# Bias table row built later on VectorE, and bias products ahead of all score products in a run

## What was changed

VectorE's piece `2` moves from the third place of its order to the place behind the first two `u` pieces. In TensorE's program, a run of consecutive `s` letters is now one call: first the bias products of all near steps in the run, each with `start=True` in its bank, and then the score products of all steps in the run, each step signalled as its products are issued. Before, each step did its score products, then its bias products, and then signalled.

```diff
--- before.py
+++ after.py
@@ -1,3 +1,4 @@
+import itertools
 import math
 from contextlib import ExitStack
 
@@ -90,7 +91,7 @@
         "ceeeeSgeeeeceooMoeeceegeeeLRcyoooyccyccycccccGGGGGGGGGGGGGGGGGGGGQQNNGGGGQQNNGGGGGGGGGGGGQQNNGGGGQQNNGGGGGGGGGGGGGGQQNGGNGGGGQQNGGNGGGGGGGGQ"
         "QNGGNGGGGGGGGQZQZ"),
     "dve": (
-        "012vvqgvvqguuq6v8vu34q7vvu5uuuuuuuuuuuuygqyyyrlodgsmrlofFdTsmfFMCCCqCqrloTdVsmfqFyrloTdAUsmgfFqAUAyUAUTgyrlodsmfyFrlodgTsmfFMCCCqCrlogdTsVmf"
+        "01vvqgvvqguu2q6v8vu34q7vvu5uuuuuuuuuuuuygqyyyrlodgsmrlofFdTsmfFMCCCqCqrloTdVsmfqFyrloTdAUsmgfFqAUAyUAUTgyrlodsmfyFrlodgTsmfFMCCCqCrlogdTsVmf"
         "FqrloqdysTAUmfgFAUAqUAUyTgyrlodsmfyFrlodgTsmfFMCCCqCrlogdTsVmfFqrloqdyTAUsmgfAUAUFcyAUcTgrloydsmcfFrlocdysmfgFTcMrloCCcdCCgsTmfFVcAUrloAccdU"
         "AcTsmcUfFcTAUccccwWwWwWwWwWwWwWwWwWwWRijRhijhGDwWGDwWRijRhijhGDwWGDwWwWwWwWwWRijRhijhGDwWGDwWRijRhijhGDwWGDwWwWwWwWwWwWRijRhijhwWwWwWRijRhij"
         "hwWwWwWwWwWRijRhijhHwWwWHwWwWwWRnzzijRnzijzEE"),
@@ -574,26 +575,33 @@
             q.wait_ge("ysq", no["ysq", t, 3])
             chain(ps[FB][:, :], lambda c: onesdiv[:, :], lambda c: ysq[:, c, :], 4).then_inc(signals["var"], 1)
 
-        def scores(i):
+        def near(i):
+
             h, t, j = STEPS[i]
-            hs = h % 2
-            c0 = 128 * max(0, j - 4 * t)
-            ncol = 512 - c0
-            sb = plan.bank["scores", i]
-            wait_emptied(("scores", i))
-            q.wait_ge("q", no["q", h, t])
-            q.wait_ge("k", no["k", h, j // 4])
-            for c in range(2):
-                pr = slice(c * 64, (c + 1) * 64)
-                ins = e.matmul(ps[sb[c]][:, 0:ncol], kT[hs][pr, j * 128:(j + 1) * 128], qT[hs][pr, t * 512 + c0:(t + 1) * 512],
-                               start=True, stop=True)
-            near = (128, 256) if j == 4 * t - 1 else (0, 128) if j == 4 * t + 3 else (0, 256) if j >= 4 * t else None
-            if near is not None:
-                q.wait_ge("bt8", 1)
-                lo, hi = near
-                for c in range(2):
-                    ins = e.matmul(ps[sb[c]][:, 0:hi - lo], anti[:, :], BT8[:, h, lo:hi], start=False, stop=True, skip_group_check=True)
-            ins.then_inc(signals["scores"], 1)
+            return (128, 256) if j == 4 * t - 1 else (0, 128) if j == 4 * t + 3 else (0, 256) if j >= 4 * t else None
+
+        def scores(steps):
+
+            for i in steps:
+                if near(i) is not None:
+                    h = STEPS[i][0]
+                    lo, hi = near(i)
+                    wait_emptied(("scores", i))
+                    q.wait_ge("bt8", 1)
+                    for bank in plan.bank["scores", i]:
+                        e.matmul(ps[bank][:, 0:hi - lo], anti[:, :], BT8[:, h, lo:hi], start=True, stop=False, skip_group_check=True)
+            for i in steps:
+                h, t, j = STEPS[i]
+                hs = h % 2
+                c0 = 128 * max(0, j - 4 * t)
+                wait_emptied(("scores", i))
+                q.wait_ge("q", no["q", h, t])
+                q.wait_ge("k", no["k", h, j // 4])
+                for c, bank in enumerate(plan.bank["scores", i]):
+                    pr = slice(c * 64, (c + 1) * 64)
+                    ins = e.matmul(ps[bank][:, 0:512 - c0], kT[hs][pr, j * 128:(j + 1) * 128], qT[hs][pr, t * 512 + c0:(t + 1) * 512],
+                                   start=near(i) is None, stop=True, skip_group_check=True)
+                ins.then_inc(signals["scores"], 1)
 
         def pv(i):
             h, t, j = STEPS[i]
@@ -666,7 +674,7 @@
                                        start=(c == 0), stop=(c == KC - 1))
             ins.then_inc(signals["out"], 1)
 
-        for item in order["pe"]:
+        for n, item in enumerate(order["pe"]):
             kind, *a = item
             if kind == "init":
                 quarter(*a)
@@ -682,7 +690,10 @@
             elif kind == "var":
                 var(*a)
             elif kind == "scores":
-                scores(*a)
+
+                if order["pe"][n - 1][0] != "scores":
+                    run = itertools.takewhile(lambda x: x[0] == "scores", order["pe"][n:])
+                    scores([i for _, i in run])
             elif kind == "pv":
                 pv(*a)
             elif kind == "tr":
```

## What the kernel has to compute

```python
s = jnp.einsum('bqhcd,bkhcd->bhcqk', q_i, k).astype(jnp.float32) * scale  # (B,H,2,Q,S)
bias = rel_bias.astype(jnp.float32)[t5_causal_bucket(q_pos, k_pos)]      # (Q,S,H)
...
s = jnp.where(mask, s + bias, -1e30)
p = jax.nn.softmax(s, axis=-1)
p = p[:, :, 0] - lam * p[:, :, 1]                                        # (B,H,Q,S)
return jnp.einsum('bhqk,bkhe->bqhe', p.astype(v.dtype), v)              # (B,Q,H,2d)
```

## Baseline

| what | value |
|---|---|
| time, median of 3 runs | 673.01 us |
| the profiled execution's own time | 674.94 us |
| its span, slowest core | 673.4 us |
| spans of the 8 cores | 667.6 to 673.4 us |
| TensorE busy (PE) | 605.1 us, 90% |
| ScalarE busy (ACT) | 306.3 us, 45% |
| VectorE busy (DVE) | 298.0 us, 44% |
| TensorE busy from 28.30 to 53.00 us | 0.00 us |
| TensorE busy from 144.00 to 416.00 us (attention) | 260.53 us |
| ScalarE busy in the same stretch | 202.47 us |
| TensorE idle there that an exponential ended, before scores (L588) | 1.3 us in 3 waits |
| granted clock, 144.00 to 416.00 us | 1.00 of full speed |

### Profiler output for the unedited kernel

How to read it: one execution, slowest core, us unless ns; L and a number is a source line. 1 busy time by engine, 2 the same in 40 slices (tenths; PEclk the granted TensorE clock), 3 DMA queues, 4 the chain that set the end, 5 groups by cost and what they waited for, 6 DMA issues and landing times.

```text
span 673.4 us, 12452 instructions; the slowest of 8 cores (667.6 to 673.4 us)
## 1 busy us (share of the span) xinstructions
PE 605.1 (90%) x4282; PEld 313.5 (47%) x4282; DVE 298.0 (44%) x524; ACT 306.3 (45%) x462; POOL 214.7 (32%) x214
## 2 busy tenths in 40 slices
PE   4508999999999999989999899599999999999993
PEld 1203444445555555545555454244444444466771
DVE  1002432121365545554565556842236626634466
ACT  0100211136768777967788675222233324424342
POOL 8000000000316142513252435683222222227853
PEclk9857999999999999999999999799999999999997
DMA  8993026201310112111101061179623103302322
GB/s 107 167 159 54 0 58 132 35 13 50 84 38 23 42 48 44 45 46 47 28 17 41 13 126 64 31 121 207 111 64 126 63 21 113 118 1 95 127 95 94
DMA packets 28322, 48.27 MB, mean 72 GB/s; under 512 B 6079, under 2 KB 19812, under 8 KB 27876
## 3 DMA queue, kind: packets, MB, share of 16 engines
q0 software_dynamic: 9152, 19.93, 18.7%
q1 hardware_dynamic: 19108, 27.54, 13.2%
HBM read 50.13 MB, written 8.39 MB: 87 GB/s over the span
## 4 chain that ended last, share of the span: by engine, by line
PE 73%; DMA 8%; DVE 6%; issue 5%; POOL 5%; ACT 2%; SPq 1%; DVEq 0%; POOLq 0%; ACTq 0%
PE pd L508 44%; PE pd L665 8%; PE pd L614 7%; PE pd L588 5%; DMA xT<-xt 5%; PE pd L563 4%; PE pd L595 3%; PE pd L531 2%; DMA ohs<-onehot 1%; DMA wg<-w_gate 1%; SPq L1222 1%; DVE od L977 1%; DMA u<-upad 1%; POOL xT L1078 1%; POOL rstd L1157 1%
## 5 line engine op out<-in xcount | busy, mean ns | idle before, releaser
L731 ACT ACTIVATE pT<-pd 128x1024 bf16<-128x1024 f32 (+3 forms) x160 | 138.7, 902 | 38.6 <-PE pd L588 18.7
L508 PE MATMUL pd<-xT,wg 128*128 128x512 bf16 (+1 forms) x640 | 117.4, 336 | 1.6 <-DMA wg<-w_gate 1.6
L614 PE MATMUL pd<-vaug,pT 128*128 128x130 bf16 x1088 | 85.3, 220 | 2.4 <-ACT osb L740 1.5
L508 PEld LDWEIGHTS pd<-xT,wg 128*128 128x128 bf16 x640 | 62.5, 98 | 50.8 <-issue 2.0
L614 PEld LDWEIGHTS pd<-vaug,pT 128*128 128x128 bf16 x1088 | 67.3, 98 | 33.0 <-issue 23.4
L508 PE MATMUL pd<-xT,wh 128*128 128x512 bf16 x336 | 79.0, 379 | 4.0 <-DVE sga L814 3.0
L780 ACT ACTIVATE sg<-pd 128x512 f32<-128x512 f32 (+1 forms) x80 | 39.0, 508 | 87.8 <-PE pd L508 77.1
L1170 POOL TENSOR_TENSOR mergedT<-sg,sg 128x512 bf16<-128x512 f32 (+1 forms) x40 | 45.8, 1147 | 87.7 <-DVE sg L1002 87.7
L704 ACT ACTIVATE th<-pd 128x512 f32<-128x512 f32 x48 | 28.5, 599 | 69.7 <-PE pd L508 57.6
L665 PE MATMUL pd<-wout,mergedT 128*128 128x512 bf16 x256 | 56.7, 379 | 0.2 <-POOL mergedT L1170 0.2
L508 PE MATMUL pd<-xT,wab 128*128 128x512 bf16 x256 | 55.7, 379 | 0.0
(11 more groups left out here) (121 smaller groups left out, 762.3 us busy)
## 6 DMA issues: line engine op xcount, KB each, us to landing
xres<-x SPq DMA_DIRECT2D x16, 512.0 KB, 3.6
y<-hres SPq DMA_DIRECT2D x14, 512.0 KB, 2.7
u<-upad SPq DMA_DIRECT2D x192, 33.8 KB, 1.9
wg<-w_gate POOLq DMA_DIRECT2D x8, 512.0 KB, 14.6
wh<-w_head POOLq DMA_DIRECT2D x3, 768.0 KB, 8.4
u<-upad SPq DMA_DIRECT2D x64, 33.7 KB, 1.9
xT<-xt POOLq DMA_DIRECT2D x8, 256.0 KB, 17.0
wab<-w_ab POOLq DMA_DIRECT2D x4, 512.0 KB, 16.2
```

Source lines behind the costliest of these rows:

```text
L508: ins = e.matmul(out, left(c), right(c), start=(c == 0), stop=(c == n - 1))
L614: ins = e.matmul(ps[own][:, col:col + 130], pT[i % 4][:, c, (rr - r) * 128:(rr - r + 1) * 128], vaug[:, j, h, :], start=(j == 0 and first) ...
L731: e.activation(out=pT[i % 4][:, :, 0:ncol], in_=src[:, :, 0:ncol], func=AF.Exp, scale=SCALE).then_inc(signals["exp"], 1)
```

## Measured

Change in run time: -3.3%.

The changed kernel takes 650.13 us (median of 4 runs, 649.61 to 650.81). The ratio to the kernel before is 0.9666 with a 95% interval of 0.9647 to 0.9685: faster by 3.3%. In the profiled execution the spans of the cores are 644.7 to 648.1 us (before 667.6 to 673.4 us).

A forecast was written before the change was run, and what follows sets the result against it. The prediction took TensorE to bound both stages that the change touches. From 673 us it took 24 us for the first stage and 4 us for the attention stage, giving 645 us, range 639 to 652.

The forecast's parts named there:

- faster by over 2%: Whole kernel: moving VectorE's bias piece lifts TensorE's 25.02 us first-stage wait; chance 0.94 for faster by over 2%.
- the next tokens would set no new wait: First stage: next tokens' quarters land by about 32.5 us, needed only after three rounds over the seven banks.
- the predicted 24 us: First stage: 24 of the 25 us that TensorE waited for a value bank come back.
- nearly all of the first stage's gain would stay in the time: First stage to end: TensorE stays the limit, so nearly all of the 24 us shows in the time.
- two changes of form in each of 26 runs: Attention stage: two fewer switches between 64-row and 128-row products per run, 26 x 0.22 = 5.7 us gained.
- the later exponential gives some of it back: Attention stage: both bank pairs needed before first scores, first exponential later; ScalarE has slack, so 2 us off.
- The rival: Attention stage: 0.902 us wait in each of 28 runs, 25 us in all, about 670 us; within 2% had chance 0.05.
- The sum, 645 us: Whole kernel: 673 - 24 - 4 = 645 us, first-stage gain plus net attention-stage gain.

## Looking back

### Why the prediction was right in its direction and too high in its gain

- That the kernel would get faster by over 2%, because TensorE's 25 us wait in the first stage was VectorE's wait for the one-hot load: right. Moving this piece alone brought the kernel to 653.9 us, ratio 0.9691, and this is the main cause of the measured outcome: the 22.7 to 25.0 us that TensorE stood idle for the first value bank on the eight cores are gone.
- That the next tokens would set no new wait behind it: right. TensorE finished both groups of seven banks at 38.65 us against 67.61 us before, 29 us earlier on the slowest cores and 26.4 us by the medians of the eight. That is more than the predicted 24 us, for two reasons that it left out: the slowest core of after had the first group done at 26.6 us, 1.6 us ahead of the slowest core of before, and without the long idle time the second group of banks runs at the full clock throughout. Before, the first eight products behind the wait ran at a granted clock of 0.50 and took 0.42 us each instead of 0.22 us, and the whole group took 14.5 us instead of 12.1 us.
- That nearly all of the first stage's gain would stay in the time: this is the step that failed. The prediction looked for new waits among the token loads only. With TensorE earlier, VectorE reached its lambda piece, which stands ahead of the next value copy, before the last small parameter load had landed, and waited 8.23 us. TensorE lost 4.7 us idle and about 2.9 us more at the half clock. Of the 29 us, 21.3 us were left at the first value product (by the medians of the cores 20.0 of 26.4 us). With this piece and the convolution weights moved later the kernel took 644.4 us, ratio 0.9541 against the change's 0.9666, and its first value product came 26.6 us earlier than before by the medians: then the whole head start stays. The ratio makes 642 us of the 673.0 us of before, near the forecast of 645 us, which had left this wait out.
- That two changes of form in each of 26 runs are worth 0.22 us a run: right in size where it was looked at, 1.02 against 0.80 us in a run of two near steps. That the later exponential gives some of it back: right too. Predicted were 5.7 less 2, so 3.7 us, where the 2 us were an estimate from no row; the attention stage got 3.6 us shorter (3.3 us by the median of the cores), and the new order alone gave a ratio of 0.9950, 3.4 us of 675. In a run whose first exponential started 0.21 us later for it, the next near step's bias products, which need the banks that it reads, came 0.19 us late. Against a kernel with the bias products first but each step by itself, 17 of the 21 runs with both steps near kept their 0.21 us. Without the grouping the stage kept only 0.9 us of the 3.6 us.
- The rival, that the wait for the second pair of banks would cost a whole exponential in each of 28 runs and 25 us in all: it fell. In the kernel with the new order alone the table of waits has one wait before bias products for an exponential, of 0.7 us, and the attention stage got 3.4 us shorter, not 25 us longer.
- The sum, 645 us, came out 5 us below the measured 650.1 us, inside the range. On the slowest cores the first stage gave 21.3 us, not 24 us, the attention stage 3.6 us, not 4 us; the other 2 us are the distance of the profiled executions from the medians. The missing term is the new wait, about 7.6 us in the trace. About 5 us of it were covered, as the head start was 29 us and not 24 us. Two terms of opposite sign were left out, and that the time still fell inside the range is in part luck.

The Trainium skill, on the page "TensorE: Matmul & The Clock Gate", section "What's actually happening", says that the throttled clock is the default and activity releases it. The traces agree: both idle times, 25 us before and 4.7 us after, were followed by products at 0.50 of the full clock, and the kernel without the second one stayed at 1.00 there.

### What to carry to other kernels

An in-order engine that empties banks must not have a piece in front of the copies that waits for a late load. When such a piece is moved, look at every later piece that waits for a load of the same batch: the engines now reach them earlier by the whole gain, while the loads land when they did. Look too at what holds the load back: here SyncE issued the small loads only at 41.2 us, behind a token load, and issuing them earlier is another cure that no run here tried. Price a wait of TensorE with the clock behind it, here 4.7 us idle and 2.9 us slow. Products of different row forms are worth grouping, but the exponential behind them starts later, and part of the gain is given back where the next products need the banks that it empties.

### What the runs showed that was not expected

The idle time of TensorE was cheap to see and its echo was not: a wait of 4.7 us cost about 7.6 us, since the 16 products behind it took 6.4 us instead of 3.5 us. And the 0.11 us of each change of form stand in no row of TensorE's waits; they show only when the time from one start to the next is held against the same products without the change.
